# A hybrid decoder layer on eight cores: a third slab inside the first projection, products of zeros ahead of the input, squares and early copies in another order

## Chip, cores, metric

The kernel runs on all eight cores of one Trainium2 chip, each with its own 64 prompt tokens and one decoding sequence. The metric is the device time of the slowest core in microseconds. Before the change it is 645.21 us (median of three runs, 643.37 to 645.47).

## What is computed

One layer of a hybrid decoder. Attention over a sliding window and a gated linear recurrence work side by side on one normalized input, and their outputs are projected together; an MLP follows.

```python
u = rmsnorm(h, norm_mix_g[l])
z = u @ w_in[l]
q, k, v, xr, gr = jnp.split(z, split_at, axis=-1)
attn, k_buf, v_buf = attend(q, k, v, l)
xc, conv_new = causal_conv(xr, conv_prev, conv_w[l], conv_b[l])
hr, lru_new = rg_lru(xc, pos, lru_prev, w_gate_a[l], b_gate_a[l], w_gate_x[l], b_gate_x[l], lru_lambda[l])
rec = (hr * jax.nn.gelu(gr.astype(jnp.float32))).astype(h.dtype)
mixed = jnp.concatenate([rmsnorm(attn.reshape(B, T, ATTN_W), attn_out_g[l]), rmsnorm(rec, rec_out_g[l])], axis=-1)
h = h + mixed @ w_out[l]
hid = jnp.square(jax.nn.relu(rmsnorm(h, norm_mlp_g[l]) @ w_up[l]))
h = h + hid @ w_down[l]
```

Widths: the model is 2048, attention 8 heads of 128 with 2 key heads, the recurrence 1024 (8 blocks of 128), the MLP 8192. A core keeps T = 536 columns of input (the prompt up to its own tokens, and 8 decoding tokens), since the recurrence needs the whole history; all else is computed for its own 72 rows, keys and values also for the 128 rows before.

## The kernel before

All weights of the layer are one sequence of 172 slabs of 128 x 2048 fp32 (1 MB). They are loaded in order by SyncE's queue into a ring of 9 places (`RING`), which later grows by 9 more. A slab goes through three steps. ScalarE copies it, rounded to fp32r, into one of three buffers w_hi (`high(s)`, line 820). VectorE subtracts this copy from the raw slab and writes the remainder over it (`low(s)`, line 1066). TensorE multiplies w_hi with the high and the low part of the activations, and w_lo with the high part: three products where plain fp32 would need four passes. The semaphores are hi_ready and lo_ready (a slab's parts exist), hi_used (w_hi may be overwritten) and slab_used (the place may be loaded again).

The input projection holds slabs 0 to 27. An "xr" slab (0, 5, 10, 15, 18, 21, 24, 27; list `X_SLAB`) is one block of 128 channels of the recurrence over all 16 k and all 536 columns: 96 products of 268 columns (`xr`, line 531; the first one `xr_first`, line 502). Slabs 1 to 4 are keys and values (24 products of 512 columns each, rows of 128 and of 72), 6 to 9 and 11 to 14 are q, then two gr slabs in each block (12 products each, `rows`, line 560).

At the start nothing is there: the parameters, eight pieces of x (two k each) and the first slabs are loaded interleaved, and slab 0 comes as two halves. ScalarE makes x_hi of a k (line 836), VectorE x_lo (line 1106), and TensorE follows k by k. Slab 1 (the first quarter of keys and values) is multiplied inside the first projection, after k 0 to 3 (`kv_first`, line 575); slabs 2, 3 and 4 come after the projection. ScalarE squares x in four groups (`squares`, line 850), VectorE adds them up to x_whole, TensorE sums over channels (`input_sums`, line 646, inside slab 4), the reciprocal root is spread over all partitions (`spread_r`, line 654, inside xr(1)) and copied to rb. With rb the first block's xp, conv (`taps`, line 1169) and gates (line 637) can go on.

The recurrence of a block n is a chain over three engines, written out by hand: `gates(n)` on TensorE, then `gate_tanhs(n)` on ScalarE (a table load, two tanh, exp, tanh), one high copy, `tau_root(n)` (table load, root); `decay(n)` on VectorE, one low, `states(n)` with the scan (line 1195), `branch_out(n+1)`, which reads the next xr result from PSUM into xp (line 1163), and, over ScalarE's `tap0(n+1)`, `taps(n+1)`. xr(n+1) writes the PSUM banks that branch_out(n) reads, so xr(n) for n from 2 waits for xp_ready n. `gates(n)` waits for conv_ready n+1. In the kernel before gates(0) stands in the low half of xr(1), gates(1) in the high half of xr(2) after k = 4 (20 products), gates(2) after slab 13.

`slabs_ahead(n)` says which slabs ScalarE and VectorE prepare within block n: the first of them stands in the middle of the chain (and for n = 1 more before tap0), the rest comes after tap0(n) and taps(n). Before, they are 8 to 11 in block 1 and 12 to 16 in block 2; slab 7 is the last before the loop.

Of the kernel before, what the change touches and what calls it, by code (L numbers as in the profile page):

```python
# [17 lines left out]
F32 = mybir.dt.float32  # L18
# [65 lines left out]
GATES_AFTER = [0, 0, 3] + [2] * (NB - 3)  # L84
# [35 lines left out]
S_SUMS = X_SLAB[1] - 1  # L120
S_EARLY = X_SLAB[1] + 2
X_HALF = KT // 2
SQ = 4


def slabs_ahead(n):

    return list(range(S_EARLY + 1 if n == 1 else X_SLAB[n] + 2, X_SLAB[n + 1] + 2))


def nth(s):

    return 2 - s if s < 2 else s + 1
# [68 lines left out]
def hymba_core(nc, weights, x_t, x_own, params, consts, rel_bias, onehot, gy_mask, key_mask, w_gates, cache_kt,  # L202
# [129 lines left out]
    hs_own = others("hs_own", [NB, OWN])  # L332

# [25 lines left out]
    hi_ready, lo_ready, hi_used, slab_used = sem("hi_ready"), sem("lo_ready"), sem("hi_used"), sem("slab_used")  # L359
    first_landed, hi_half, lo_half, raw_out = sem("first_landed"), sem("hi_half"), sem("lo_half"), sem("raw_out")  # L360
# [47 lines left out]
    def _(sp):  # L408
# [21 lines left out]
        for i in range(KT // XG):  # L430
            sp.dma_start(x_raw[:, XG * i:XG * (i + 1), :], x_t[:, XG * i:XG * (i + 1), :]).then_inc(x_landed[i], 16)  # L431
            if i == 0:
                sp.dma_start(w_raw[0][:, 0:half], weights[0, :, 0:half]).then_inc(first_landed, 16)
            if i == 1:
                slab_load(1)
            if i == 2:
                sp.dma_start(w_raw[0][:, half:], weights[0, :, half:]).then_inc(slab_landed[0], 16)  # L437
        slab_load(2)
# [4 lines left out]
        for s in range(3, RING):  # L443
            slab_load(s)
# [42 lines left out]
    def _(pe):  # L487
        def xr_first():

            for k0 in range(0, KT, KS):  # L490
                for w, xs in ((w_hi[0], (x_hi, x_lo)), (w_lo[0], (x_hi,))):
                    if k0 == 0:
                        pe.wait_ge(hi_half if w is w_hi[0] else lo_half, 1)
                    elif k0 == X_HALF:
                        pe.wait_ge(hi_ready if w is w_hi[0] else lo_ready, 2)
                    for k in range(k0, k0 + KS):
                        if w is w_hi[0]:
                            pe.wait_ge(xhi_ready, k + 1)
                            pe.wait_ge(xlo_ready, k + 1)
                        for x in xs:  # L500
                            for half in range(2):
                                ins = nc.tensor.matmul(ps[:, half, 0:HALF], w[:, k * P:(k + 1) * P],
                                                       x[:, k, half * HALF:(half + 1) * HALF],
                                                       start=k == 0 and x is x_hi and w is w_hi[0], stop=k == KT - 1 and w is w_lo[0])
                    if k == KT - 1 and w is w_hi[0]:
                        ins.then_inc(hi_used, 1)
                if k0 == 0:
                    kv_first()
            ins.then_inc(slab_used, 1)

        def xr(n):
# [8 lines left out]
            hi, lo = w_hi[s % HI_RING], w_lo[PLACE[s]]  # L520
# [3 lines left out]
            for k0 in range(0, KT, step):  # L524
                for w, xs in ((hi, (x_hi, x_lo)), (lo, (x_hi,))):
                    if k0 == 0 and w is lo:
                        pe.wait_ge(lo_ready, s + 1)
                    for k in range(k0, k0 + step):
                        for x in xs:
                            for half in range(2):  # L530
                                ins = nc.tensor.matmul(ps[:, half, 0:HALF], w[:, k * P:(k + 1) * P],  # L531
                                                       x[:, k, half * HALF:(half + 1) * HALF],
                                                       start=k == 0 and x is x_hi and w is hi, stop=k == KT - 1 and w is lo)
                        if w is hi and k == KT - 1:
                            ins.then_inc(hi_used, 1)
# [12 lines left out]
        def rows(s, k0, outs, first, last):  # L548
            wh, wl = w_hi[s % HI_RING], w_lo[PLACE[s]]
            pe.wait_ge(hi_ready, s + 1)  # L550
            for w in (wh, wl):
                if w is wl:
                    ins.then_inc(hi_used, 1)
                    if s == S_SUMS:
                        input_sums()
                    pe.wait_ge(lo_ready, s + 1)
# [8 lines left out]
        def kv_first():  # L565

            k0, wh, wl = 0, w_hi[1], w_lo[1]
            pe.wait_ge(hi_ready, 1)
            for w in (wh, wl):
                if w is wl:  # L570
                    pe.wait_ge(lo_ready, 1)
                for bank, t0, t1 in ((6, PREV0, OWN0), (7, OWN0, T)):
                    for j in range(KS):
                        for x in (x_hi, x_lo) if w is wh else (x_hi,):
                            ins = nc.tensor.matmul(ps[0:t1 - t0, bank, :], x[:, k0 + j, t0:t1], w[:, j * CB:(j + 1) * CB],
                                                   start=j == 0 and w is wh and x is x_hi, stop=False)
# [173 lines left out]

        for n in range(NB):
# [58 lines left out]
    def _(act):  # L810
        A = nc.scalar.activation

        def high(s):
# [3 lines left out]
            if s >= HI_RING:  # L817
                act.wait_ge(hi_used, nth(s - HI_RING))
                act.wait_ge(lo_ready, nth(s - HI_RING))
            A(w_hi[s % HI_RING][:, :], w_raw[PLACE[s]][:, :], ACT.Copy).then_inc(hi_ready, 1)  # L820
# [5 lines left out]
        def small_root(n, name, rows=OWN):  # L826
            root(n, nrm[0:rows, NRM[name], 0:1], nrm[0:rows, NRM[name], 1:2])

# [4 lines left out]
        for k in range(KT):  # L833
# [12 lines left out]
        def squares(i):  # L846

            c = slice(SQ * i, SQ * (i + 1))
            act.wait_ge(xlo_ready, SQ * (i + 1))
            A(x_raw[:, c, :], x_raw[:, c, :], ACT.Square).then_inc(x_squared, 1)  # L850
# [12 lines left out]
        high(5)  # L863
# [101 lines left out]
        tap0(0)  # L965
        for n in range(1, NB):
# [90 lines left out]
    def _(dve):  # L1057
# [3 lines left out]
        def low(s):  # L1061
# [4 lines left out]
            v.tensor_tensor(w_lo[p][:, :], w_raw[p][:, :], w_hi[s % HI_RING][:, :].bitcast(F32), ALU.subtract).then_inc(lo_ready, 1)  # L1066
# [16 lines left out]

        v.memset(r_tm[:, 0, :], 1.0)
# [19 lines left out]
        for k in range(KT):  # L1104
# [9 lines left out]
            if k == 7:  # L1114
                dve.wait_ge(hi_ready, 2)
# [17 lines left out]
        low(4)  # L1133
# [7 lines left out]
        low(5)  # L1141
# [5 lines left out]
        low(6)  # L1147
# [376 lines left out]
```

## Time and profile before

| | before |
|---|---|
| median of three runs | 645.21 us |
| lowest, highest | 643.37, 645.47 us |
| profiled execution | 644.65 us |
| its span, slowest core (core 1) | 642.7 us |
| spans of the eight cores | 637.2 to 642.7 us |
| TensorE busy | 610.1 us (95%) |
| VectorE busy | 522.4 us (81%) |
| ScalarE busy | 441.4 us (69%) |
| HBM read | 187.69 MB |

The span is counted from the first to the last instruction of the slowest core. "PE" is TensorE, "DVE" VectorE, "ACT" ScalarE; "idle before" in brackets is the time for which an engine stood still before an instruction, with what released it. A product in plain fp32 shows as two records. Records with a count are several instructions merged, and overlap a little, as products are pipelined. The granted clock is the share of 2.4 GHz that TensorE was given.

### The profile page before, as it was taken

What the parts mean: (1) busy time and instruction counts of PE and PEld (TensorE: products, weight loads), DVE (VectorE), ACT (ScalarE), POOL (GpSimd) and SP (SyncE); (2) the same over time, 40 slices, a digit from 0 to 9 for tenths busy, and PEclk for the clock granted to TensorE, in tenths of its full rate; (3) what the DMA queues carried; (4) which work ended last, traced back from release to release, by engine and by line L of the source; (5) the groups of instructions that cost most, each with busy time, mean ns of one, the idle gap of its engine ahead of it and who ended that gap; (6) DMA issues with size and microseconds to landing.
All of it is one profiled execution on the core that took longest, in us unless ns stands there. A gap on an engine that the chain in (4) does not pass through costs nothing.

```text
span 642.7 us, 7714 instructions; the slowest of 8 cores (637.2 to 642.7 us)
## 1 busy us (share of the span) xinstructions
PE 610.1 (95%) x3053; PEld 414.2 (64%) x3053; DVE 522.4 (81%) x511; ACT 441.4 (69%) x375; POOL 0.2 (0%) x4
## 2 busy tenths in 40 slices
PE   2979989999999989999999999999999999999994
PEld 2858776988798745666666666666666666554562
DVE  4786579796868899989898988889888887777873
ACT  3874666686668776787777777777677666656661
POOL 0000000000000000000000000000000000000000
PEclk9979999999999999999999999999999999999898
DMA  8998759655379979799999999999999999999981
GB/s 220 303 333 263 253 122 342 218 178 205 131 270 305 341 273 321 277 331 339 321 348 342 333 344 329 342 347 347 326 344 338 343 342 340 338 329 344 348 306 37
DMA packets 30149, 189.74 MB, mean 295 GB/s; under 512 B 3705, under 2 KB 6497, under 8 KB 8153
## 3 DMA queue, kind: packets, MB, share of 16 engines
q1 hardware_dynamic: 29166, 188.22, 87.1%
q10 hardware_dynamic: 948, 1.04, 0.6%
q8 instruction: 24, 0.39, 0.2%
q14 instruction: 11, 0.09, 0.1%
HBM read 187.69 MB, written 1.80 MB: 295 GB/s over the span
## 4 chain that ended last, share of the span: by engine, by line
PE 76%; DMA 9%; DVE 8%; ACT 3%; SPq 2%; issue 1%; ACTq 0%; DVEq 0%
PE ps L560 60%; PE ps L531 11%; DMA w_raw<-weights 9%; DVE w_lo L1066 4%; PE ps L637 2%; ACT w_hi L820 1%; PE ps L674 1%; SPq L431 1%; DVE xp L1195 1%; PE ps L768 1%; SPq L442 0%; ACT L885 0%; DVE xc L1169 0%; SPq L437 0%; DVE h L1344 0%
## 5 line engine op out<-in xcount | busy, mean ns | idle before, releaser
L1066 DVE TENSOR_TENSOR w_lo<-w_raw,w_hi 128x2048 fp32r<-128x2048 f32 x171 | 390.3, 2289 | 65.7 <-ACT w_hi L820 64.9
L820 ACT ACTIVATE w_hi<-w_raw 128x2048 fp32r<-128x2048 f32 x171 | 325.6, 1914 | 99.6 <-PE ps L560 45.2
L560 PE MATMUL ps<-w_hi,hid_hi 128*72 128x512 f32 x256 | 101.0, 395 | 1.1 <-ACT w_hi L820 1.1
L560 PE MATMUL ps<-w_hi,u_hi 128*72 128x512 f32 x256 | 101.3, 396 | 0.0
L560 PE MATMUL ps<-w_hi,hid_lo 128*72 128x512 f32 x256 | 101.3, 396 | 0.0
L560 PE MATMUL ps<-w_hi,u_lo 128*72 128x512 f32 x256 | 100.2, 392 | 0.0
L560 PE MATMUL ps<-w_lo,hid_hi 128*72 128x512 f32 x256 | 70.5, 397 | 0.7 <-DVE w_lo L1066 0.6
L560 PE MATMUL ps<-w_lo,u_hi 128*72 128x512 f32 x256 | 69.5, 393 | 0.0
L560 PEld LDWEIGHTS ps<-w_hi,hid_hi 128*72 128x72 f32 x256 | 36.2, 141 | 25.9 <-issue 3.7
L560 PEld LDWEIGHTS ps<-w_lo,hid_hi 128*72 128x72 f32 x256 | 35.6, 142 | 26.5 <-DVE w_lo L1066 5.3
L560 PEld LDWEIGHTS ps<-w_hi,hid_lo 128*72 128x72 f32 x256 | 36.3, 142 | 22.9 <-issue 0.4
L560 PEld LDWEIGHTS ps<-w_lo,u_hi 128*72 128x72 f32 x256 | 36.2, 141 | 22.9
L560 PEld LDWEIGHTS ps<-w_hi,u_hi 128*72 128x72 f32 x256 | 36.2, 141 | 21.4
L560 PEld LDWEIGHTS ps<-w_hi,u_lo 128*72 128x72 f32 x256 | 36.1, 141 | 21.4
L531 PE MATMUL ps<-x_hi,w_hi 128*128 128x268 f32 x224 | 47.0, 291 | 0.0
L531 PE MATMUL ps<-x_lo,w_hi 128*128 128x268 f32 x224 | 45.9, 286 | 0.0
L560 PE MATMUL ps<-w_hi,x_hi 128*72 128x512 f32 (+1 forms) x88 | 37.1, 421 | 4.1 <-ACT w_hi L820 4.1
L560 PE MATMUL ps<-w_hi,x_lo 128*72 128x512 f32 (+1 forms) x88 | 36.2, 412 | 0.0
L531 PEld LDWEIGHTS ps<-x_hi,w_hi 128*128 128x128 f32 x224 | 35.4, 188 | 1.2 <-issue 0.4
L531 PEld LDWEIGHTS ps<-x_lo,w_hi 128*128 128x128 f32 x224 | 34.9, 188 | 0.0
L531 PE MATMUL ps<-x_hi,w_lo 128*128 128x268 f32 x224 | 29.7, 287 | 0.0
L531 PEld LDWEIGHTS ps<-x_hi,w_lo 128*128 128x128 f32 x224 | 28.5, 188 | 0.1
(221 smaller groups left out, 567.3 us busy)
## 6 DMA issues: line engine op xcount, KB each, us to landing
w_raw<-weights SPq DMA_DIRECT2D x171, 1024.0 KB, 17.4
x_raw<-x_t SPq DMA_DIRECT2D x8, 536.0 KB, 13.5
w_raw<-weights SPq DMA_DIRECT2D x2, 512.0 KB, 10.9
gate_w<-w_gates ACTq DMA_DIRECT2D x6, 128.0 KB, 5.2
h<-x_own SPq DMA_DIRECT2D x1, 576.0 KB
gy_dram<-gy SPq DMA_DIRECT2D x1, 512.0 KB
bias_p<-gy_dram SPq DMA_DIRECT2D x8, 48.0 KB
y<-h SPq DMA_DIRECT2D x1, 324.0 KB
```

The lines of the kernel that those rows point to most:

```text
L431: sp.dma_start(x_raw[:, XG * i:XG * (i + 1), :], x_t[:, XG * i:XG * (i + 1), :]).then_inc(x_landed[i], 16)
L531: ins = nc.tensor.matmul(ps[:, half, 0:HALF], w[:, k * P:(k + 1) * P], x[:, k, half * HALF:(half + 1) * HALF], start=k == 0 and x is x_hi ...
L560: ins = nc.tensor.matmul(ps[0:t1 - t0, bank, :], x[:, k0 + j, t0:t1], w[:, j * CB:(j + 1) * CB], start=first and j == 0 and w is wh and x ...
L637: ins = nc.tensor.matmul(ps[:, 2 + 2 * gi + c, 0:w], gate_w[:, n % 2, gi, :], xc[:, c * LH:c * LH + w], start=True, stop=True)
L674: ins = nc.tensor.transpose(ps[:, bank, j * OWN:(j + 1) * OWN], src[0:OWN, j * P:(j + 1) * P], ident[0:OWN, 0:OWN])
L768: ins = nc.tensor.matmul(ps[0:OWN, GAIN_BANKS[j], :], ones[0:1, 0:OWN], gain[0:1, j * CB:(j + 1) * CB], start=True, stop=True)
L820: A(w_hi[s % HI_RING][:, :], w_raw[PLACE[s]][:, :], ACT.Copy).then_inc(hi_ready, 1)
L1066: v.tensor_tensor(w_lo[p][:, :], w_raw[p][:, :], w_hi[s % HI_RING][:, :].bitcast(F32), ALU.subtract).then_inc(lo_ready, 1)
L1195: step(v.tensor_tensor_scan(hs[:, :], t_e[:, :], t_x[:, :], 0.0, ALU.mult, ALU.add))
```

## The change

Slab 2 also goes into the first projection: the projection's first half is now followed, after k 0 to 3 and after k 4 to 7, by one quarter of keys and values (`kv_first(1)`, `kv_first(2)`). Slabs 3 and 4 remain behind it. The loads are reordered to suit: slab 2 is issued after the fourth piece of x, the second half of slab 0 after the fifth, and slabs 3 and 4 stand ahead of the constants, the relative bias and the gate weights. TensorE starts with 15 products of a tile of zeros in plain fp32 (128 x 256 each), whose results are not used; VectorE fills the tile first. The copies of slab 2 and of slab 0's second half are made after k = 7 and k = 9; one group of squares comes before slab 2's copy, and the third and fourth group come behind the copy of raw. Because the order of use changed, slab 2's predecessor counts and the buffers of w_hi are renumbered (`nth`, `hi_at`).

The input sums leave slab 4 and stand in xr(1) after k = 4; the spreading of r goes to k = 13 and the bias row into the low half. gates(0) leaves xr(1) and comes behind slab 6, gates(1) goes from the high half of xr(2) to its low half after k = 4, gates(2) from slab 13 to slab 14. The keys are turned one slab later. ScalarE and VectorE prepare slabs 8 and 9 before the loop; within it block 1 has 10 to 12 and block 2 has 13 to 16.

```diff
-GATES_AFTER = [0, 0, 3] + [2] * (NB - 3)
+GATES_AFTER = [0, 0, 4] + [2] * (NB - 3)
...
-S_SUMS = X_SLAB[1] - 1
-S_EARLY = X_SLAB[1] + 2
+WARM = 15
+
+S_EARLY = X_SLAB[1] + 4
...
 def slabs_ahead(n):
-    return list(range(S_EARLY + 1 if n == 1 else X_SLAB[n] + 2, X_SLAB[n + 1] + 2))
+    first = {1: S_EARLY + 1, 2: X_SLAB[2] + 3}.get(n, X_SLAB[n] + 2)
+    return list(range(first, X_SLAB[n + 1] + (3 if n == 1 else 2)))
...
-    return 2 - s if s < 2 else s + 1
+    return 3 if s == 0 else s if s < 3 else s + 1
+
+def hi_at(s):
+    return s if s < HI_RING else (s + 1) % HI_RING
...
             if i == 1:
                 slab_load(1)
-            if i == 2:
+            if i == 3:
+                slab_load(2)
+            if i == 4:
                 sp.dma_start(w_raw[0][:, half:], weights[0, :, half:]).then_inc(slab_landed[0], 16)
-        slab_load(2)
+        slab_load(3)
+        slab_load(4)
         sp.dma_start(con[:, :, :], consts).then_inc(con_landed, 16)
...
-        for s in range(3, RING):
+        for s in range(5, RING):
...
+        def warm_up():
+            pe.wait_ge(zeroed, 1)
+            for i in range(WARM):
+                nc.tensor.matmul(ps[:, 5, 0:CB // 2], zeros[:, 0:P], zeros[:, :], start=True, stop=True)
...
-                if k0 == 0:
-                    kv_first()
+                if k0 < X_HALF:
+                    kv_first(1 + k0 // KS)
...
                         if w is hi and n == 1 and k == KS:
+                            input_sums()
+                        if w is hi and n == 1 and k == 3 * KS + 1:
                             spread_r()
-                        if w is hi and n == 1 and k == 2 * KS:
+                        if w is lo and n == 1 and k == KS:
                             bias_rows()
-                        if w is lo and n == 1 and k == KS:
-                            gates(0)
-                        if w is hi and n == 2 and k == KS:
+                        if w is lo and n == 2 and k == KS:
                             gates(1)
...
+        warm_up()
         for n in range(NB):
             xr(n)
...
-            first = X_SLAB[n] + (1 if n else 2)
+            first = X_SLAB[n] + (1 if n else 3)
             for j, s in enumerate(range(first, X_SLAB[n + 1])):
                 slab(s)
-                if j == int(n == 1):
+                if n == 1 and j == 0:
+                    gates(0)
+                if j == (2 if n == 1 else 0):
                     attention(n)
...
             if k == 7:
+                squares(0)
+                high(2)
+            if k == 9:
                 act.wait_ge(slab_landed[0], 16)
                 A(w_hi[0][:, half:], w_raw[0][:, half:], ACT.Copy).then_inc(hi_ready, 1)
...
-        squares(0)
-        high(2)
         squares(1)
-        squares(2)
         high(3)
-        squares(3)
-        high(4)
-        act.wait_ge(slab_used, 2)
+        act.wait_ge(slab_used, nth(0))
         for i in range(2):
             ins = A(raw[:, i * HALF:(i + 1) * HALF], ps[:, i, 0:HALF], ACT.Copy)
         ins.then_inc(raw_out, 1)
+        squares(2)
+        high(4)
+        squares(3)
         high(5)
...
         tap0(0)
+        high(8)
+        high(9)
         for n in range(1, NB):
...
-        low(2)
         dve.wait_ge(x_squared, 2)
         step(add_squares(SQ, SQ))
+        low(3)
         dve.wait_ge(x_squared, 3)
         step(add_squares(SQ, 2 * SQ))
-        low(3)
+        low(4)
...
-        low(4)
+        low(5)
...
-        low(5)
+        low(6)
...
-        low(6)
+        low(7)
         dve.wait_ge(rb_ready, 1)
...
         branch_out(0)
+        taps(0)
         dve.wait_ge(gy_summed, 1)
...
-        taps(0)
-        low(7)
+        low(8)
+        low(9)
```

## Rows read from the trace of the kernel before

**Rows 1.** The page's head: the span, and busy time of each engine.

```profile
span 642.7 us, 7714 instructions; the slowest of 8 cores (637.2 to 642.7 us)
...
PE 610.1 (95%) x3053; PEld 414.2 (64%) x3053; DVE 522.4 (81%) x511; ACT 441.4 (69%) x375; POOL 0.2 (0%) x4
```

**Rows 2.** Spans and granted clock, three of the eight cores.

```profile
core 0: 638.3 us, clock 0.988
core 1: 642.7 us, clock 0.986
...
core 6: 641.0 us, clock 0.988
```

**Rows 3.** Timeline of TensorE, core 1, 0 to 60 us.

```profile
11.37 0.81 PE L502 MATMUL ps<-x_hi,w_hi 128*128 128x268 f32 x2 [11.37 <-ACT w_hi L839]
...
17.18 0.50 PE L575 MATMUL ps<-w_hi,x_hi 128*128 128x512 f32 x1
...
32.41 0.50 PE L560 MATMUL ps<-w_hi,x_hi 128*128 128x512 f32 x1 [0.53 <-ACT w_hi L820]
...
41.34 0.80 PE L560 MATMUL ps<-w_hi,x_hi 128*128 128x512 f32 x1 [3.10 <-ACT w_hi L820]
...
53.49 1.01 PE L646 MATMUL ps<-con,x_raw 128*112 128x1 f32 x10
...
56.29 0.41 PE L531 MATMUL ps<-x_hi,w_hi 128*128 128x268 f32 x2
```

**Rows 4.** Windows, core 1 (busy, count; last granted clock, DMA share, GB/s).

```profile
40.00:50.00 10.00, 8.66 (x25) 5.99 (x26) 8.54 (x5) 8.44 (x7) 0.00 (x0) 0.66 0.94 326
```

**Rows 5.** Timeline of ScalarE, core 1, fill.

```profile
27.29 1.38 ACT L836 ACTIVATE x_hi<-x_raw,par 128x536 fp32r<-128x536 f32 x2 [0.46 <-DMA x_raw<-x_t]
...
39.38 1.91 ACT L820 ACTIVATE w_hi<-w_raw 128x2048 fp32r<-128x2048 f32 x1 [3.25 <-DMA w_raw<-weights]
```

**Rows 6.** Timeline of TensorE, core 0: the input sums.

```profile
48.26 1.01 PE L646 MATMUL ps<-con,x_raw 128*112 128x1 f32 x10
```

**Rows 7.** Chain of work that ended last, core 1: start, us, what.

```profile
58.93 1.22 PE ps L654 x10
...
62.17 0.52 PE ps L659 x2
...
88.01 1.84 PE ps L637 x8
...
111.29 2.76 PE ps L560 x12
114.06 11.86 PE ps L531 x96
```

**Rows 8.** Timeline of TensorE, core 1, 60 to 115 us.

```profile
67.42 1.98 PE L637 MATMUL ps<-xc,gate_w 128*128 128x270 f32 x8
...
84.39 1.15 PE L560 MATMUL ps<-w_lo,x_hi 128*72 128x512 f32 x4 [1.75 <-DVE w_lo L1066]
...
105.47 0.45 PE L560 MATMUL ps<-w_hi,x_hi 128*72 128x512 f32 x1 [0.45 <-ACT w_hi L820]
...
108.31 1.16 PE L560 MATMUL ps<-w_lo,x_hi 128*72 128x512 f32 x4 [0.78 <-DVE w_lo L1066]
```

**Rows 9.** Timeline of VectorE, core 1, 80 to 115 us.

```profile
81.85 0.16 DVE L1163 TENSOR_TENSOR xp<-ps,rb 128x8 f32<-128x8 f32 x1
...
105.97 8.90 DVE L1066 TENSOR_TENSOR w_lo<-w_raw,w_hi 128x2048 fp32r<-128x2048 f32 x4
```

**Rows 10.** Timeline of ScalarE, core 1, 100 to 115 us.

```profile
103.50 7.31 ACT L820 ACTIVATE w_hi<-w_raw 128x2048 fp32r<-128x2048 f32 x4
```

**Rows 11.** Timeline of TensorE, core 0, around 234 us.

```profile
234.23 1.98 PE L560 MATMUL ps<-w_lo,o_hi 128*72 128x512 f32 x4 [3.15 <-DVE w_lo L1066]
```

**Rows 12.** Windows of core 1, loads during the fill and later.

```profile
30.00:40.00 10.00, 7.71 (x40) 5.53 (x38) 6.98 (x3) 6.75 (x5) 0.00 (x0) 1.00 0.98 301
...
320.00:350.00 30.00, 30.00 (x138) 18.54 (x137) 26.89 (x18) 22.50 (x17) 0.00 (x0) 1.00 1.00 342
```

More of the change, by code:

```diff
@@ L332, in hymba_core @@
     hs_own = others("hs_own", [NB, OWN])
+    zeros = sb("zeros", [CB // 2], F32, reg_q)
     raw = sb("raw", [T], F32, reg_q + 4 * 3 * CB)
@@ L359, in hymba_core @@
     hi_ready, lo_ready, hi_used, slab_used = sem("hi_ready"), sem("lo_ready"), sem("hi_used"), sem("slab_used")
+    zeroed = sem("zeroed")
     first_landed, hi_half, lo_half, raw_out = sem("first_landed"), sem("hi_half"), sem("lo_half"), sem("raw_out")
@@ L494, in xr_first @@
                     elif k0 == X_HALF:
-                        pe.wait_ge(hi_ready if w is w_hi[0] else lo_ready, 2)
+                        pe.wait_ge(hi_ready if w is w_hi[0] else lo_ready, nth(0))
                     for k in range(k0, k0 + KS):
@@ L519, in xr @@
                 pe.wait_ge(xp_ready, n)
-            hi, lo = w_hi[s % HI_RING], w_lo[PLACE[s]]
+            hi, lo = w_hi[hi_at(s)], w_lo[PLACE[s]]
             step = KS if n == NB - 1 else KT
@@ L548, in rows @@
         def rows(s, k0, outs, first, last):
-            wh, wl = w_hi[s % HI_RING], w_lo[PLACE[s]]
+            wh, wl = w_hi[hi_at(s)], w_lo[PLACE[s]]
             pe.wait_ge(hi_ready, s + 1)
@@ L553, in rows @@
                     ins.then_inc(hi_used, 1)
-                    if s == S_SUMS:
-                        input_sums()
                     pe.wait_ge(lo_ready, s + 1)
@@ L563, in rows, with kv_first @@
             ins.then_inc(slab_used, 1)
-        def kv_first():
-            k0, wh, wl = 0, w_hi[1], w_lo[1]
-            pe.wait_ge(hi_ready, 1)
+        def kv_first(s):
+            k0, wh, wl = KS * (s - 1), w_hi[s], w_lo[s]
+            pe.wait_ge(hi_ready, nth(s))
             for w in (wh, wl):
                 if w is wl:
-                    pe.wait_ge(lo_ready, 1)
+                    pe.wait_ge(lo_ready, nth(s))
                 for bank, t0, t1 in ((6, PREV0, OWN0), (7, OWN0, T)):
@@ L575, in kv_first @@
                             ins = nc.tensor.matmul(ps[0:t1 - t0, bank, :], x[:, k0 + j, t0:t1], w[:, j * CB:(j + 1) * CB],
-                                                   start=j == 0 and w is wh and x is x_hi, stop=False)
+                                                   start=s == 1 and j == 0 and w is wh and x is x_hi, stop=False)
                     if w is wh and bank == 7:
@@ L817, in high @@
             if s >= HI_RING:
-                act.wait_ge(hi_used, nth(s - HI_RING))
-                act.wait_ge(lo_ready, nth(s - HI_RING))
-            A(w_hi[s % HI_RING][:, :], w_raw[PLACE[s]][:, :], ACT.Copy).then_inc(hi_ready, 1)
+                act.wait_ge(hi_used, s - HI_RING + 1)
+                act.wait_ge(lo_ready, s - HI_RING + 1)
+            A(w_hi[hi_at(s)][:, :], w_raw[PLACE[s]][:, :], ACT.Copy).then_inc(hi_ready, 1)
         def root(n, src, dst):
@@ L827, in small_root, with squares @@
             root(n, nrm[0:rows, NRM[name], 0:1], nrm[0:rows, NRM[name], 1:2])
+        def squares(i):
+            c = slice(SQ * i, SQ * (i + 1))
+            act.wait_ge(xlo_ready, SQ * (i + 1))
+            A(x_raw[:, c, :], x_raw[:, c, :], ACT.Square).then_inc(x_squared, 1)
         act.wait_ge(sp_exp, 1)
@@ L842, in _ @@
             if k == 7:
+                squares(0)
+                high(2)
+            if k == 9:
                 act.wait_ge(slab_landed[0], 16)
                 A(w_hi[0][:, half:], w_raw[0][:, half:], ACT.Copy).then_inc(hi_ready, 1)
[L846 to L850, printed above, removed]
-        squares(0)
-        high(2)
         squares(1)
-        squares(2)
         high(3)
-        squares(3)
-        high(4)
-        act.wait_ge(slab_used, 2)
+        act.wait_ge(slab_used, nth(0))
         for i in range(2):
@@ L1065, in low @@
             p = PLACE[s]
-            v.tensor_tensor(w_lo[p][:, :], w_raw[p][:, :], w_hi[s % HI_RING][:, :].bitcast(F32), ALU.subtract).then_inc(lo_ready, 1)
+            v.tensor_tensor(w_lo[p][:, :], w_raw[p][:, :], w_hi[hi_at(s)][:, :].bitcast(F32), ALU.subtract).then_inc(lo_ready, 1)
         def rsqrt(n, var, a, root, dst):
@@ L1081, in small_rsqrt @@
             return rsqrt(n, *(nrm[0:rows, NRM[name], i:i + 1] for i in (0, 3, 1, 2)))
+        v.memset(zeros[:, :], 0.0).then_inc(zeroed, 1)
         v.memset(r_tm[:, 0, :], 1.0)
@@ L1114, in _ @@
             if k == 7:
-                dve.wait_ge(hi_ready, 2)
+                low(2)
+            if k == 9:
+                dve.wait_ge(hi_ready, nth(0))
                 v.tensor_tensor(w_lo[0][:, half:], w_raw[0][:, half:], w_hi[0][:, half:].bitcast(F32), ALU.subtract)\
```

## Prediction

> **What bounds the kernel now.** I read the page's head first [rows 1]: TensorE is busy for 610.1 of 642.7 us. A mean of this kind hides stages, so next came the spans of the cores [rows 2]: core 1 is the slowest, the next one is core 6 with 641.0. Then TensorE's timeline over the fill [rows 3], where the reader should look at the brackets: it starts at 11.37, loses 0.53 us before slab 2 and 3.10 us before slab 3, whose first product runs at 41.34, and behind that wait its clock is down (0.66 granted over these ten us, so at half for 6.8 of them) [rows 4]. The wait before slab 3 is a load: ScalarE, which copies the slab to w_hi, waits 3.25 us for it to land and starts at 39.38 [rows 5]. Core 0 has its input sums at 48.26 [rows 6] where core 1 has them at 53.49 [rows 3]; cores 2 to 7 have them between 47.4 and 49.9. So core 1 had an accident of 5 us that the others did not have, and two cores have to be followed: core 1, and the kind of core 0. Behind the fill I read TensorE between the gates of block 0 and the third xr slab [rows 8], with the two engines that feed it [rows 9, 10]; the idle brackets are 1.75, 0.45 and 0.78 us there. Last, the windows [rows 12]: the DMA engines are full from about 290 us on (share 1.00, 342 GB/s), but the queue that issues loads waits for slabs that TensorE frees, so a delay of TensorE before 200 us delays the loads as well.
>
> **Fill, what it could gain.** Slab 1 stays where it was in the queue, so the first kv part can start no earlier than now, 17.18 us [rows 3]. From there to xr(1), TensorE has 12 of 16 k of the first projection, 72 products at 11.86/96 = 0.124 us [rows 7], 8.9 us, and slabs 1 to 4, 96 products at 2.76/12 = 0.230 us [rows 7], 22.1 us. The input sums leave this stretch. Without a wait, xr(1) starts at 17.2 + 31.0 = 48.2. Can the data keep up? The last pair of x landed for 27.29 [rows 5]; now slab 2 (1.05 MB) is ahead of it, 3.5 us at 301 GB/s [rows 12], so 30.8, split by 33.0, and TensorE reaches it only at 34.2 (17.2, two kv slabs of 5.5 and eight k of 0.74). Slab 3 no longer stands behind the constants and gates: another 3.5 us, 34.3, copied by about 36.2 behind one group of squares; TensorE wants it at 37.1. That is tight (1 us) but fits. Now xr(1) starts at 56.29 on core 1, and at 48.26 + (56.29 - 53.49) = 51.1 on core 0. So the fill is worth 8.1 us on core 1 and 2.9 us on a core of the usual kind, 1.0 of it only because the sums moved behind xr(1)'s start.
>
> **Products of zeros.** 15 products of 128x256 in plain fp32. The gate products of the same kind take 1.84 us for 4 of 270 columns [rows 7], 0.46 each at full clock, so 0.44 here and 0.87 at half clock: 15 take 6.5 to 13 us from about 1.2 us on. They end between 7.7 and 14.3, against a first real product at 11.37. At the worst 2.9 us late, of which the wait for slab 1 hides about half; at the best the 24 products before 17.18 run at 0.124 us, half of what they take now, and then TensorE waits for slab 1 anyway. The value for core 1 is zero, within -1 and +1.5; the zeros read nothing that is loaded, and the memset ahead of them lies in time in which VectorE waits for parameters. The Trainium skill (TensorE: Matmul & The Clock Gate, the part on the clock gate) says that the half clock is the resting state and activity lifts it; by that the zeros do their work. The trace agrees in kind: the row at 11.37 has 0.81 us for a pair of 268 columns, the one at 56.29 has 0.41 [rows 3]. It changes no term, as the load of slab 1 rules the start of the kv part.
>
> **Squares, sums, spread.** With squares(2) behind the copy of raw, x_whole comes at about 49 us by the same durations. Sums at xr(1) + 2.5, spread_r at xr(1) + 7.7, the rows of r on VectorE ready at about that time: bounds 0 and 1 us. The conv of block 0 is then ready some 14.5 us after xr(1)'s start, and gates(0) asks for it at 17.4. No term. Extra loads ahead of the constants delay these by 7 us, which nothing wants before 50 us.
>
> **Gates(0) moved behind slab 6.** New end of gates(0): xr(1) 11.86, sums 1.01 [rows 3], spread 1.22, bias row 0.52, slab 6 2.76, gates 1.84 [rows 7], together 19.2 us after xr(1)'s start: 67.4 us. From the end of gates(0) a chain runs over ScalarE and VectorE (two tanh, exp, tanh, a high copy, root, decay, a low, the scan, the branch) to the xp that xr(2) waits for: now from 69.40 [rows 8] to 82.01 [rows 9], 12.6 us. The diff leaves each of its links in place (high and low are those of slab 10 now, the same durations). Before, TensorE had the rest of xr(1), four slabs and the keys to do in that time; now it has slabs 7, 8, 9 and the keys, 3 x 2.76 + 0.4 = 8.7 us. **A wait of 3.9 us opens before xr(2)**, which starts at 67.4 + 12.6 = 80.0. Today xr(2) starts 29.2 us after xr(1) (88.01 less 20 products); then 31.8.
>
> **Gates(1) moved into the low part of xr(2).** It comes after 74 products instead of 20: 9.1 us after the start, and ends at xr(2) + 11.0 = 91.0. From its end a second chain counts: it ends now at 89.85 [rows 7]; ScalarE begins its four high copies at 103.50 [rows 10], 13.65 later, and TensorE starts the slab of the first of them at 105.47, 15.6 later; VectorE's low for it starts at 105.97 [rows 9] and releases TensorE at 108.31 [rows 8]; gates(2) ends at 111.29 [rows 7], 21.4 after gates(1). In the new order the first of these copies is slab 14's and no longer slab 13's, one slab (2.76 us) in reserve, but gates(1) was moved by 6.7 us. TensorE reaches slab 14 at gates(1) + 2.7 + 3 x 2.76 + 0.3 = 11.3 and finds it at 15.6: **a second wait of 4.3 us**, and gates(2) then ends at 91.0 + 21.4 = 112.4 and xr(3) follows at once. Today one slab lies between (114.06 [rows 7]), and on core 0 all this is 5.2 us earlier, 108.8. From xr(3) on the order is today's, TensorE is the limit, and I find no wait that gives the time back.
>
> **The clock.** Both new waits are longer than those behind which the clock fell. On core 1 the products after its 3.10 us ran at 1.2 GHz [rows 4] until 47.3: 14 products of 0.43 instead of 0.23, 2.8 us. On core 0 a wait of 3.15 us ends at 234.23 and four products take 1.98 us [rows 11] where they take 1.15 at 84.39, after a wait of only 1.75 [rows 8]; with three more products at half clock that wait costs 1.4. All eight cores lose clock at that place. So 1.4 to 2.8 us for the first wait, and 0.4 to 1.8 for the second, where the low part's own wait hides 1 us: 1.8 to 4.6, taken as 3.2. The Trainium skill (TensorE: Matmul & The Clock Gate, HAM oscillation) says the same against this change: bursts with idle time between them start cold each time. If that did not hold here, the sum would be 3.2 us less (first rival).
>
> **Sum.** xr(3) starts at 112.4 + 3.2 = 115.6. That is 1.5 us later than now on core 1 and 6.8 later on a core of core 0's kind; core 6, whose sums come 0.5 us after core 0's, 6.3 later. Core 1 would end at 644.2, core 6 at 647.3, so the slowest core is 4.6 us later than the 642.7 of the profiled execution. How much of a lead reaches the end? Core 0 is 5.2 us ahead of core 1 at the sums and 4.4 at the end; core 6 is 4.7 ahead and 1.7 at the end [rows 2]: the full DMA engines take some of it back. A shift of all cores also shifts the loads, so I take nearly all: 4.6 less 0.8, 3.8. The profiled execution took 644.65 us, 1.95 more than its span, and the median of three runs is 645.21: 645.2 + 3.8 = **649.0 us**.
>
> **Rivals.**
> 1. Waits open, but the clock stays up or the tail absorbs more. Then 3.6 us later for core 0's kind and 1.7 earlier for core 1: 645 to 647. For it: the chip's loads are full at the end, and cores differ by less there. Against it: the waits of 3.10 and 3.15 us in this trace both cost clock [rows 3, 11]. 22%.
> 2. The waits don't open, since the chains are shorter than read or overlap slabs that I placed wrongly. Then all of the fill's gain stays: 5 to 8 us on core 1, 2.9 on the rest, plus the 3.0 us of idle brackets [rows 8], in part. The slowest core then ends near 638.5: about 641 us, faster. It decides at one point: xp is ready before TensorE has done slab 9, so a chain under 8.7 us instead of 12.6. The same chain takes 12.6 us on core 0 too. 13%.
> 3. The fill isn't contiguous: slab 3 or x comes 2 us later than worked out by bytes, or the zeros run at half clock throughout and hold TensorE until 14.3. This adds 1.5 to 3 us before both waits, since the chains start at TensorE's place: 651 to 653. 12%.
> My forecast, with both waits and clock (647.2 to 651), has 53%.
>
> **How the numbers follow.** Measurement can tell about 0.3%, 1.9 us, from no change. Slower: 53 + 12 + half of rival 1's 22 = 0.76, less 0.04 for a straggling core such as core 1 that sets today's time in more runs than I assume: 0.72. Same: the other half and those 0.04, 0.15. Faster: 0.13. The range leaves out rival 2 and the end of rival 3: from 644.5, rival 1 with a little more absorbed, to 653.
>
> **What would show it.** TensorE idle before xr(2) of 3.5 to 4.3 us, released by VectorE's xp; idle before slab 14 of 4 us or more, released by ScalarE's w_hi; granted clock 0.5 behind both; xr(1) starting at 48 to 49.5 on all cores with no wait over 1 us between 17 and 48; xr(3) at 114 to 117; the first real products 0.12 us apart. The prediction is wrong if xr(2) starts before 78 us, if slab 14 starts without a wait, or if the later part of the kernel gives back more than 2 us.

## The result, and the profile after

The changed kernel takes 650.6 us (median of 4 runs, 648.19 to 651.09), the kernel before, timed beside it on the same chip, 645.1 (643.37 to 645.47). The ratio is 1.0083, with a 95% interval of 1.0052 to 1.0114: 5.5 us slower. The prediction said 649.0 (644.5 to 653.0), slower.

The page's head of the kernel after, and from the view of the cores the slowest, the fastest and the medians:

```profile
span 648.3 us, 7775 instructions; the slowest of 8 cores (642.2 to 648.3 us)
...
PE 619.5 (96%) x3083; PEld 420.8 (65%) x3083; DVE 522.5 (81%) x512; ACT 441.3 (68%) x375; POOL 0.2 (0%) x4
```

```profile
core 5: 648.3 us, clock 0.981
core 6: 642.2 us, clock 0.983
...
die 0 (median of its cores): 645.8 us, clock 0.983
die 1 (median of its cores): 644.7 us, clock 0.982
```

TensorE's share of the span is higher than before [rows 1], and the kernel is slower: 9 us of the 619.5 are products of zeros, and products at half clock count double. All eight cores moved: the mean of their spans is 645.6 us, and was 639.8. So one core's timeline can stand for the others. Here is TensorE's on core 5 (start, duration, line, operation, out<-in, count, and the idle time ahead of it with what ended it), to be laid beside [rows 3, 8]:

```profile
1.18 9.04 PE L504 MATMUL ps<-zeros 128*128 128x256 f32 x30 [1.18 <-DVE zeros L1107]
11.77 0.51 PE L520 MATMUL ps<-x_hi,w_hi 128*128 128x268 f32 x2 [1.54 <-ACT w_hi L865]
...
14.37 0.49 PE L520 MATMUL ps<-x_hi,w_hi 128*128 128x268 f32 x2 [1.35 <-DVE x_lo L1130]
...
18.08 0.50 PE L591 MATMUL ps<-w_hi,x_hi 128*128 128x512 f32 x1 [1.31 <-ACT w_hi L840]
...
49.31 0.41 PE L549 MATMUL ps<-x_hi,w_hi 128*128 128x268 f32 x2
...
51.79 1.01 PE L662 MATMUL ps<-con,x_raw 128*112 128x1 f32 x10
...
66.80 1.99 PE L653 MATMUL ps<-xc,gate_w 128*128 128x270 f32 x8
...
81.44 0.81 PE L549 MATMUL ps<-x_hi,w_hi 128*128 128x268 f32 x2 [4.00 <-DVE xp L1189]
...
92.02 1.98 PE L653 MATMUL ps<-xc,gate_w 128*128 128x270 f32 x8
...
109.64 0.70 PE L576 MATMUL ps<-w_hi,x_hi 128*72 128x512 f32 x1 [4.35 <-ACT w_hi L840]
...
114.83 2.12 PE L653 MATMUL ps<-xc,gate_w 128*128 128x270 f32 x8
116.59 0.61 PE L549 MATMUL ps<-x_hi,w_hi 128*128 128x268 f32 x2
```

The reader should see three things. Between 18.08 and 49.31 there is no bracket: the 3.10 us that core 1 waited before slab 3 [rows 3] have no counterpart. At 81.44 a bracket of 4.00 stands before xr(2); in the kernel before, xr(2) itself did not wait, and the last wait ahead of it was one of 1.75, in the low part of slab 9 [rows 8]. At 109.64 one of 4.35 stands before slab 14; the first one of this stretch was 0.45 before, ahead of slab 13. The chain before xr(2) can be read to its end: gates(0) is done at 66.80 + 1.99 = 68.79, and VectorE's xp (its timeline, core 5) at 81.39, 12.6 us later, the same 12.6 as before.

```profile
81.23 0.16 DVE L1189 TENSOR_TENSOR xp<-ps,rb 128x8 f32<-128x8 f32 x1
```

ScalarE, core 5: it waits for the xp of the next block; then come the conv and the high copies, and the first of these copies is what slab 14 waits for:

```profile
106.59 0.83 ACT L891 ACTIVATE xc<-xp,par 128x539 f32<-128x539 f32 x1 [4.06 <-DVE xp L1189]
...
107.68 5.51 ACT L840 ACTIVATE w_hi<-w_raw 128x2048 fp32r<-128x2048 f32 x3
```

Windows of core 5 behind the two waits (stretch, its length, then busy time and instructions of PE, PEld, DVE, ACT and POOL, the granted clock, the DMA share, GB/s):

```profile
78.00:90.00 12.00, 8.56 (x58) 8.56 (x59) 10.23 (x18) 4.76 (x5) 0.00 (x0) 0.86 0.42 94
106.00:116.00 10.00, 6.36 (x17) 4.02 (x18) 8.91 (x12) 7.27 (x7) 0.00 (x0) 0.66 0.99 325
```

Clock was lost in both: a mean of 0.86 over 12 us is 0.28 of them, 3.4 us, at 1.2 GHz, and 0.66 over 10 us is 6.8 us at 1.2 GHz, idle time included.

For the experiments one table carries the comparison. It holds the first products of xr(1), xr(2) and xr(3), called X1, X2 and X3, as the mean over the eight cores of each profiled execution, in us, and the ratio to the kernel before that was timed on the same chip. The row "before" comes from the one profiled execution of that kernel, so for the experiments it is from another chip.

| kernel | X1 | X2 - X1 | X3 - X2 | X3 | ratio (95% interval) |
|---|---|---|---|---|---|
| before | 51.97 | 29.08 | 28.53 | 109.58 | 1 |
| changed | 48.88 | 32.14 | 34.87 | 115.89 | 1.0083 (1.0052 to 1.0114) |
| e1_no_zeros | 48.96 | 32.13 | 34.87 | 115.95 | 1.0104 (1.0083 to 1.0125) |
| e2_filled_waits | 48.61 | 32.14 | 32.31 | 113.05 | 1.0051 (1.0034 to 1.0068) |
| e3_gates0 | 48.77 | 29.62 | 33.07 | 111.46 | 1.0030 (1.0012 to 1.0047) |
| e4_gates1 | 48.70 | 32.14 | 30.48 | 111.32 | 1.0040 (1.0024 to 1.0057) |
| e5_chain | 48.79 | 29.62 | 26.79 | 105.20 | 0.9941 (0.9920 to 0.9963) |
| e6_old_places | 48.90 | 34.35 | 28.52 | 111.77 | 1.0045 (1.0027 to 1.0062) |
| e7_zeros_alone | 51.07 | 29.09 | 28.53 | 108.69 | 1.0008 (0.9988 to 1.0028) |
| e8_changed_again | 49.53 | 32.14 | 35.10 | 116.77 | 1.0091 (1.0064 to 1.0119) |
| e9_order_alone | 51.55 | 27.12 | 26.65 | 105.33 | 0.9936 (0.9915 to 0.9956) |
| e10_chain_no_zeros | 48.86 | 29.61 | 26.80 | 105.27 | 0.9932 (0.9908 to 0.9955) |
| e11_chain_again | 48.75 | 29.61 | 26.81 | 105.17 | 0.9930 (0.9898 to 0.9961) |

Read across, the change's 6.31 us at xr(3) are -3.09 of the fill, +3.06 up to xr(2), and +6.34 between xr(2) and xr(3). Before, X1 lay between 50.24 and 56.29 by core; after, between 47.91 and 49.71. The 3.09 holds the accident of core 1: without that core X1 before is 51.35 in the mean, and e7 and e9, which have the old fill, start xr(1) at 51.07 and 51.55. So the fill is worth 2.2 to 2.7 us on a usual core. The last column follows X3: every ratio is within about 1.4 us of its kernel's shift of X3, and half of them are within 0.5.

### The profile page after: what moved, and what is told of

Its sections match the earlier page's. It is cut to its first block, busy times and chain, and to the rows that moved or that the text cites. A ratio compares the mean times of both kernels' runs of the same rounds, so it can differ in the third digit from the quotient of the medians.

```text
span 648.3 us, 7775 instructions; the slowest of 8 cores (642.2 to 648.3 us)
## 1 busy us (share of the span) xinstructions
PE 619.5 (96%) x3083; PEld 420.8 (65%) x3083; DVE 522.5 (81%) x512; ACT 441.3 (68%) x375; POOL 0.2 (0%) x4
## 4 chain that ended last, share of the span: by engine, by line
PE 82%; DMA 7%; DVE 6%; ACT 3%; issue 1%; SPq 0%; ACTq 0%; DVEq 0%
PE ps L576 61%; PE ps L549 13%; DMA w_raw<-weights 7%; DVE w_lo L1089 3%; PE ps L653 2%; PE ps L591 2%; ACT w_hi L840 2%; PE ps L520 1%; PE ps L690 1%; PE ps L787 1%; DVE xp L1221 0%; DVE h L1371 0%; PE ps L705 0%; ACT L906 0%; DVE t_x L1219 0%
## 5 line engine op out<-in xcount | busy, mean ns | idle before, releaser
L576 PE MATMUL ps<-w_hi,x_hi 128*72 128x512 f32 (+1 forms) x80 | 33.0, 412 | 4.4 <-ACT w_hi L840 4.4
L576 PE MATMUL ps<-w_hi,x_lo 128*72 128x512 f32 (+1 forms) x80 | 32.4, 405 | 0.0
## 6 DMA issues: line engine op xcount, KB each, us to landing
x_raw<-x_t SPq DMA_DIRECT2D x8, 536.0 KB, 14.3
```

## The experiments

Theory: two waits on the recurrence's chain, opened by the two moves of gates, and the clock behind them cost more than the fill gains. Rivals: the products of zeros cost (or save) the time; the clock doesn't matter; the earlier fill itself is what helps or hurts. The first four kernels ran on one chip, the next four on another, the last three on a third.

**e1_no_zeros** leaves the 15 products of zeros out of the changed kernel.

```diff
-        warm_up()
         for n in range(NB):
             xr(n)
```

> The changed kernel without the 15 products of zeros. Theory (the loss is two waits of TensorE that the new places of gates(0) and gates(1) open, and the clock that falls behind them): the waits of 4.0 us before xr(2) and 4.3 us before slab 14 stay, the first real products take 0.8 us per pair again instead of 0.5, slab 1 rules the start of the kv part, so the time is that of the changed kernel within 1 us, 650 to 651.5. Rival A (the zeros hold TensorE back or warm nothing useful and cost time): 648 to 649.5.

Measured: 1.0104, a little above what was expected, and its interval overlaps the changed kernel's. X1 is 48.96 against 48.88, and every difference behind it is the same to 0.01 us. The zeros neither cost the time nor save any that reaches xr(1).

**e2_filled_waits** puts products whose results nothing uses into both waits, so that TensorE stays active in them. The waits themselves stay as long as they were.

```diff
             else:
+                if n == 2:
+                    filler(16, 1)
                 pe.wait_ge(xp_ready, n)
...
+        def filler(count, turn):
+            pe.wait_ge(tanh_x, turn)
+            for i in range(count):
+                nc.tensor.matmul(ps[:, 5, 0:P], con[:, 0, :], con[:, 0, :], start=True, stop=True)
...
+                if s == X_SLAB[2] + 4:
+                    filler(18, 2)
                 slab(s)
```

> The changed kernel with 16 extra plain fp32 products of the identity (128 columns, result unused) in the wait before xr(2) and 18 in the wait before slab 14. The waits themselves stay, only the clock is kept up. Theory: granted clock 1.0 from 78 to 92 us and from 106 to 118 us, xr(3) starts 2.5 to 3.5 us earlier than in the changed kernel, 647 to 648.5 in all. Rival B (the clock behind the waits costs nothing, as the chains of ScalarE and VectorE rule): 650 to 651.

Measured: 1.0051. The extra products fill most of both waits (0.40 and 0.32 us of idle time are left on core 0). Windows of core 0 behind both waits, columns as above:

```profile
78.00:92.00 14.00, 13.60 (x107) 13.14 (x105) 9.79 (x18) 4.31 (x5) 0.00 (x0) 1.00 0.40 94
104.00:118.00 14.00, 12.89 (x89) 11.08 (x88) 10.81 (x13) 11.21 (x14) 0.00 (x0) 1.00 0.99 334
```

The granted clock is 1.00 in both. xr(2) still starts 32.14 us after xr(1), so the first wait's length is untouched, while X3 - X2 falls from 34.87 to 32.31. That is the price of the clock by itself: 2.56 us. The difference of the ratios, 0.0032 or 2.1 us, agrees, though the two intervals overlap a little. The Trainium skill says of such a pattern (TensorE: Matmul & The Clock Gate, HAM oscillation) that bursts with idle time between them start cold each time. The trace agrees in the main: the same waits with and without activity in them differ by these 2.56 us. But on cores 0 and 6 the first pair behind the first wait still runs at full clock (0.52 us), and the clock falls a few products later; the rows are in the last section.

**e3_gates0** puts gates(0) directly behind xr(1) again, so ahead of slab 6, and the early slabs and their copies with it.

```diff
-S_EARLY = X_SLAB[1] + 4
+S_EARLY = X_SLAB[1] + 3
...
             xr(n)
+            if n == 1:
+                gates(0)
...
-                if n == 1 and j == 0:
-                    gates(0)
...
-        high(9)
...
-        low(9)
```

> The changed kernel with gates(0) directly behind xr(1), ahead of slab 6, and slab 9 prepared in the middle of block 0's chain instead of ahead of it. Theory: gates(0) ends 2.8 us earlier, the wait before xr(2) falls from 4.0 to about 1.2 us and costs no clock; the wait before slab 14 stays at 4.3. xr(3) 4 us earlier, 646 to 647.5. Rival C (the loss comes from the fill and the order of loads, not from the chain): 650 to 651.

Measured: 1.0030. The two waits, TensorE of core 0:

```profile
77.68 0.52 PE L549 MATMUL ps<-x_hi,w_hi 128*128 128x268 f32 x2 [1.20 <-DVE xp L1188]
...
104.53 0.70 PE L576 MATMUL ps<-w_hi,x_hi 128*72 128x512 f32 x1 [4.32 <-ACT w_hi L840]
```

The first wait is down to 1.20, with the product behind it at full clock; the second stays. X2 - X1 falls by 2.52 us: the slab that gates(0) no longer stands behind is 2.76, but gates(0) now reaches its place a little before its input is ready (it starts 14.9 us after xr(1) on every core). X3 - X2 falls by 1.80, the clock behind the first wait. xr(2) starts at 78.39, so 2.66 us ahead of the kernel before: with gates(0) here, the fill's gain does reach xr(2).

**e4_gates1** puts gates(1) back from the low part of xr(2) into its high part.

```diff
-                        if w is lo and n == 2 and k == KS:
+                        if w is hi and n == 2 and k == 2 * KS + 2:
                             gates(1)
```

> The changed kernel with gates(1) in the high half of xr(2) after k = 10 instead of in its low half. Theory: the wait before xr(2) stays at 4.0 us, gates(1) ends 3.7 us earlier, the wait before slab 14 falls from 4.3 to below 1 us and costs no clock. xr(3) 4 to 5.5 us earlier, 645 to 647. Rival C: 650 to 651.

Measured: 1.0040, a little over the 1.003 at which the expectation ended. TensorE of core 0:

```profile
81.15 0.51 PE L549 MATMUL ps<-x_hi,w_hi 128*128 128x268 f32 x2 [3.98 <-DVE xp L1189]
...
105.83 0.45 PE L576 MATMUL ps<-w_hi,x_hi 128*72 128x512 f32 x1 [0.64 <-ACT w_hi L840]
...
108.67 1.14 PE L576 MATMUL ps<-w_lo,x_hi 128*72 128x512 f32 x4 [0.77 <-DVE w_lo L1089]
```

Now the first wait stays and the second is down to 0.64, near the 0.45 of before; X3 - X2 falls by 4.39 us. e3 and e4 are mirror images: each wait belongs to its own move, and each is worth about 4.4 us at xr(3) with its clock.

**e5_chain** joins e3 and e4 and takes one slab's copies out of the way between the links of block 2's chain: in the parts for n == 2, ScalarE makes one high copy and VectorE one low earlier. For n == 1 ScalarE makes one copy more at the same place, since slab 9 is no longer prepared ahead of the loop.

```diff
# e3 and e4, and:
             if n == 1:
                 high(ahead.pop(0))
+                high(ahead.pop(0))
+            if n == 2:
                 high(ahead.pop(0))
...
             branch_out(n)
-            if n == 1:
+            if n in (1, 2):
                 low(ahead.pop(0))
```

> The changed kernel with both moves (gates(0) directly behind xr(1), gates(1) in the high half of xr(2) after k = 10), and slab 14 prepared ahead of tap0(2) and taps(2) instead of behind them. Theory: 1.2 us of wait before xr(2), none over 1 us before slab 14, no clock lost; xr(3) starts 56 to 57 us after xr(1), against 67 in the changed kernel and 57.8 in the kernel before, so the fill's gain is left: 2 to 5 us under the kernel before (ratio 0.992 to 0.997). Rival C (the fill and the loads are at fault): above the kernel before, ratio 1.003 or more.

Measured: 0.9941, faster than the kernel before. A window of core 0:

```profile
104.00:118.00 14.00, 14.00 (x110) 13.70 (x109) 11.76 (x18) 8.77 (x11) 0.00 (x0) 1.00 0.98 313
```

TensorE is busy for the whole stretch in which the changed kernel waits 4.35 us. X3 is 4.4 us ahead of the kernel before. How much of this the third edit brings was not run by itself; added up from the table, e3 and e4 alone would leave X3 - X2 at 30.48 - 1.80 = 28.68, and e5 has 26.79, so an estimate is 1.9 us.

**e6_old_places** keeps the changed kernel's fill and puts the order of the blocks behind it back: gates(0), gates(1), the keys and the copies where the kernel before has them. The sums, the spreading of r and the bias row stay in xr(1) where the changed kernel has them, and VectorE still adds the bias (gy) after the conv and not ahead of it.

```diff
-GATES_AFTER = [0, 0, 4] + [2] * (NB - 3)
+GATES_AFTER = [0, 0, 3] + [2] * (NB - 3)
...
-S_EARLY = X_SLAB[1] + 4
+S_EARLY = X_SLAB[1] + 2
...
                             bias_rows()
-                        if w is lo and n == 2 and k == KS:
+                            gates(0)
+                        if w is hi and n == 2 and k == KS:
                             gates(1)
```

> The changed kernel with the gates, the keys and the slabs prepared within the blocks back in their places of before; the fill (third slab, loads, zeros, squares, sums in xr(1)) stays changed. Theory: gates(0) waits 2.6 us for its conv inside xr(1), xr(2) and what follows as in the kernel before, xr(3) about 61 us after xr(1); with an earlier xr(1) the time is that of the kernel before within 0.3%. Rival C: as slow as the changed kernel, ratio 1.007 or more.

A miss. Measured: 1.0045. The gates of block 0 wait in the middle of xr(1); TensorE of core 0 (with its sums), and of core 3:

```profile
51.72 1.01 PE L662 MATMUL ps<-con,x_raw 128*112 128x1 f32 x10
...
64.14 3.93 PE L653 MATMUL ps<-xc,gate_w 128*128 128x270 f32 x8 [2.96 <-DVE gy L1292]
```

```profile
63.78 2.06 PE L653 MATMUL ps<-xc,gate_w 128*128 128x270 f32 x8 [2.94 <-DVE gy L1292]
```

xr(1) starts 3.07 us earlier than in the kernel before, and xr(2) 2.2 us later (48.90 + 34.35 = 83.25 against 81.05). So the earlier fill with gates(0) in its old place is a loss: the chain that gates(0) waits for begins at the input sums, and these came later, not earlier. In the kernel before they stand ahead of xr(1) (48.26 on core 0 [rows 6], 49.15 in the mean of the cores); here they stand 2.5 us behind its start (51.72 on core 0, 51.38 in the mean). They could not stand much earlier either, as the squares are added up later in the changed fill. The last sums of squares on VectorE, core 0, of the kernel before and of the changed one:

```profile
42.46 4.45 DVE L1121 TENSOR_TENSOR x_raw<-x_raw 128x2144 f32<-128x2144 f32 x3
```

```profile
44.81 4.45 DVE L1147 TENSOR_TENSOR x_raw<-x_raw 128x2144 f32<-128x2144 f32 x3
```

Not all of the loss is the sums': some 0.6 of the 2.96 us is gy behind the conv on VectorE, and the clock that falls behind the wait costs another 1.5 us in the mean before xr(2). Moving gates(0) behind slab 6 makes this wait vanish and opens the one before xr(2) in its place, for 32.14 instead of 34.35; directly behind xr(1), as in e3, it is 29.62.

**e7_zeros_alone** is the kernel before with the products of zeros and their memset.

```diff
+        pe.wait_ge(zeroed, 1)
+        for i in range(15):
+            nc.tensor.matmul(ps[:, 5, 0:CB // 2], zeros[:, 0:P], zeros[:, :], start=True, stop=True)
         for n in range(NB):
...
+        v.memset(zeros[:, :], 0.0).then_inc(zeroed, 1)
```

> The kernel before with the 15 products of zeros at its start and nothing else. Theory: the first real products run at full clock, but slab 1 rules the start of the kv part: kv part 0 to 1 us earlier, ratio 0.998 to 1.000. Rival A (the zeros cost time): ratio 1.002 or more.

Measured: 1.0008 (0.9988 to 1.0028), no difference that can be told. TensorE's timeline, core 0, shows what becomes of the clock that they raise:

```profile
1.18 8.30 PE L755 MATMUL ps<-zeros 128*128 128x256 f32 x30 [1.18 <-DVE zeros L1089]
10.53 0.52 PE L504 MATMUL ps<-x_hi,w_hi 128*128 128x268 f32 x2 [1.04 <-ACT w_hi L844]
...
17.31 0.80 PE L577 MATMUL ps<-w_hi,x_hi 128*128 128x512 f32 x1 [0.60 <-ACT w_hi L825]
```

The first pair takes 0.52 us and not 0.81 [rows 3], so it is warm; but the input is late in small pieces, and at 17.31 the clock is down again.

**e8_changed_again** is the changed kernel with no edit, on the second chip.

> The changed kernel once more, beside the others of this call, as their common base. Theory: ratio 1.006 to 1.011 to the kernel before, waits of 4.0 and 4.3 us at the same two places.

Measured: 1.0091 (1.0064 to 1.0119). The result holds on another chip, and both waits are there again on all cores (3.96 to 3.99 and 4.31 to 4.34 us; the table has 32.14 and 35.10).

**e9_order_alone** is the opposite of e6: the kernel before with its own fill and no zeros, but gates(1) and the copies in an order made for the chain. gates(0) stays in the low part of xr(1), and slab 8's copies, high and low, are made ahead of the loop.

```diff
-GATES_AFTER = [0, 0, 3] + [2] * (NB - 3)
+GATES_AFTER = [0, 0, 4] + [2] * (NB - 3)
...
-S_EARLY = X_SLAB[1] + 2
+S_EARLY = X_SLAB[1] + 3
...
-                        if w is hi and n == 2 and k == KS:
+                        if w is hi and n == 2 and k == 2 * KS - 1:
                             gates(1)
...
+        high(8)
...
             if n == 1:
                 high(ahead.pop(0))
+                high(ahead.pop(0))
+            if n == 2:
                 high(ahead.pop(0))
...
+        low(8)
...
-            if n == 1:
+            if n in (1, 2):
                 low(ahead.pop(0))
```

> The kernel before, its fill untouched (one slab inside the first projection, its loads, no zeros), with the cure of e5 alone: slab 8 prepared ahead of block 0's chain, slab 14 ahead of tap0(2) and taps(2), gates(1) after k = 7 of xr(2), gates(2) behind slab 14. Theory: the idle 1.75, 0.45 and 0.78 us go, xr(3) comes about 54 us after xr(1) instead of 57.6, so 3 us of the time, ratio 0.994 to 0.997; the third slab is then worth only what e5 has over this, 0 to 1.5 us. Rival D (the gain of e5 is the changed fill's): ratio 0.998 or more.

Measured: 0.9936 (0.9915 to 0.9956), at the good end. Windows of core 0:

```profile
78.00:92.00 14.00, 14.00 (x106) 13.47 (x105) 10.98 (x15) 9.86 (x13) 0.00 (x0) 1.00 0.51 139
...
104.00:118.00 14.00, 14.00 (x110) 13.63 (x109) 10.32 (x19) 8.84 (x12) 0.00 (x0) 1.00 0.97 331
```

TensorE has no idle time in either stretch, and none between xr(1) and xr(2) either: the 27.12 us between them are its own work. xr(1) starts 2.8 us later than in e5, and xr(2) at nearly the same time (78.67 against 78.41). What e5 wins in the fill goes for the most part into the sums, which stand inside xr(1) there (1.0 us), and into its wait of 1.2 us before xr(2), the end of a chain that begins at sums 2.5 us later than those of e9 (51.27 against 48.74). So on top of the right order the third early slab and the zeros bring nothing that could be measured; the order of the gates and copies brings all of it.

**e10_chain_no_zeros** is e5 without the zeros (e1's edit on top of e5's).

> The kernel of e5 without the 15 products of zeros. Theory: as e5 within 0.2%, ratio 0.992 to 0.996, xr(1) starting at 48 to 50 us on all cores as in e5. Rival A (zeros matter where nothing else waits): 0.3% or more away from e5.

Measured: 0.9932, with every difference in the table as in e5 to 0.07 us. The zeros are worth nothing in the better order either.

**e11_chain_again** is e5 with no edit, on the third chip, beside e9 and e10.

> The kernel of e5 once more as the base of this call: ratio 0.992 to 0.996.

Measured: 0.9930 (0.9898 to 0.9961). e5, e9, e10 and e11 can't be told apart; all are faster than both the kernel before and the changed one, by 0.6 to 0.7% of the former. e9 is the smallest edit of the kernel before.

## Why the prediction held, and where its terms were off

- **The fill.** xr(1) was expected at 48.2 with no wait over 1 us between 17 and 48. It starts at 47.91 to 49.71 by core, 48.88 in the mean, so 0.7 us late. On cores 4 and 5 the wait for slab 1 is 1.35 and 1.31 us and ends just after 17; from the start of the kv part on there is none. Right in kind.
- **Zeros.** Expected to end between 7.7 and 14.3 and to be worth zero. They end at 1.18 + 9.04 = 10.2 on core 5; e1, e7 and e10 show no value on three chips. Right. The sign "first real products 0.12 us apart" holds on every core for the first pairs (0.51 or 0.52 us each for the first), but on cores 1, 3 and 7 the clock fell again by 15.18, 14.73 and 17.68 (core 1 below).
- **Squares, sums, spread.** No term was expected, and indeed none stalls TensorE in the changed kernel. But I took their move only as time that leaves the fill. e6 shows its other side: the head of the recurrence's chain moved from ahead of xr(1) to behind its start, and with gates(0) in its old place the fill's gain is then no gain at xr(2). It is not what took the gain in the changed kernel: e3 has the same late sums and starts xr(2) 2.66 us ahead of the kernel before. The place of gates(0) behind slab 6 did (2.52 us and the clock). The sum holds this through gates(0)'s place; I had not named it as a cause, and this made me expect e6 at no change.
- **The wait before xr(2).** Predicted 3.9 us, released by xp, 31.8 us from xr(1) to xr(2). Measured 3.98 to 4.01 and 32.14. The chain of 12.6 us was carried over from the trace of before and came out at 12.6. Right.
- **The wait before slab 14.** Predicted 4.3 us, with 15.6 from the end of gates(1) to slab 14. Measured 4.35, and 109.64 - 94.00 = 15.64. Right.
- **The clock.** Taken at 3.2 us, within 1.8 to 4.6. e2 puts it at 2.56, e3 the first wait's part at 1.80, so that 0.8 is left for the second. The mechanism was right and the size 0.6 us too high: the 3.2 was the middle of a range whose upper end came from one core's 3.10 us wait [rows 4], where the row of 3.15 us with 1.4 [rows 11] was nearer.
- **xr(3).** 115.6 predicted, 115.89 measured as the mean (114.20 to 117.35 by core). That it fits to 0.3 us is luck in part: xr(1) came 0.7 later than worked out, the way to xr(2) took 0.3 more, and the rest with the clock 0.7 less.
- **The sum's last line.** Here is the term that was mis-sized most: +3.8 us forecast, +5.5 measured. I took 0.8 off for a tail that gives something back, and counted the slowest core from core 1's 642.7, an accident of its fill. The mean shift of X3 is 6.31 us and that of the spans 5.76, so the tail took 0.55 of it; and the timed runs moved by about this shift of all cores. There was a straggler after the change as well: the slowest core is 2.9 us above the mean before (642.7 against 639.8) and 2.7 after (648.3 against 645.6), and it is another core. Had I taken the mean of the cores, 115.6 less 109.58 and then less 0.8, so 5.2, the forecast would have been 650.4.
- **The rivals.** The first (clock stays up or the tail absorbs more) falls to the windows of 0.86 and 0.66 above. The second (waits don't open) falls to the brackets of 4.00 and 4.35. The third (fill not contiguous) falls to the gap-free 18 to 49 us.

One thing is still open: e4 and e7 end 0.9 to 1.4 us later than their X3 says, and the changed kernel ends 1.0 and 1.3 us earlier in its two timings. The intervals are about as wide as that, and no run here looked further.

## What to carry to other kernels

Before work is moved ahead of a chain's first link, ask whether the link itself comes earlier: in e6 3 us were won at the start of xr(1), and more than that was lost before xr(2), as the chain ran from the input sums. Count the cover of each chain (12.6 and 15.6 us) against TensorE's work between its ends, slab by slab; when a slab or a group of gates crosses a chain's end, the cover changes by its whole length, and the clock comes on top: the two waits of 8.35 us together cost 2.56 us more. And where the cores are staggered by accident in one profiled execution, price a shift by their mean, not by the straggler.

## What the runs showed that I had not expected

The same wait can cost clock or not. In e6 all cores wait 2.93 to 2.96 us before gates(0); on seven of them the clock fell (the gate products take 3.00 to 3.93 us), on core 3 it didn't (2.06). The waits of 1.20 in e3 and of 1.75 in the kernel before cost none, those of 3.96 and more before xr(2) in the changed kernel cost it on every core.

A first product at full speed behind a wait doesn't mean that the wait was free. TensorE's timeline of the changed kernel, core 0, before xr(2):

```profile
80.63 0.52 PE L549 MATMUL ps<-x_hi,w_hi 128*128 128x268 f32 x2 [3.98 <-DVE xp L1189]
80.98 0.41 PE L549 MATMUL ps<-x_lo,w_hi 128*128 128x268 f32 x2
...
81.50 0.65 PE L549 MATMUL ps<-x_lo,w_hi 128*128 128x268 f32 x2
```

The pairs behind the wait of 3.98 us take 0.52 and 0.41, and from 81.50 on they take 0.65, with no other wait between. On core 5 the first pair takes 0.81 at once.

Clock raised in advance can be lost if the input is then late. In the changed kernel's core 1, TensorE's timeline behind the zeros:

```profile
12.77 0.51 PE L520 MATMUL ps<-x_hi,w_hi 128*128 128x268 f32 x2 [3.31 <-ACT w_hi L865]
...
15.18 0.78 PE L520 MATMUL ps<-x_hi,w_hi 128*128 128x268 f32 x2 [1.16 <-DVE x_lo L1130]
```

Behind the wait of 3.31 us the first pair still runs in 0.51, and behind a second one of 1.16 the pair at 15.18 takes 0.78. Which of the two waits brought the clock down is not shown.
